# Merge gates as a 2x2 block product with seven products instead of one long product, with the sums of x formed on GpSimd

## The edit

The gates x @ merge_w are written as a 2x2 block product: x in halves of its channels and halves of its tokens, the weights in quadrants by input half and by gate (neighbourhood attention or mLSTM). Each of 16 steps gives 128 channels of both gates for all tokens by seven products, each of eight matmuls of 512 columns and eight of 256. Four sums of x blocks per channel block are formed on GpSimd during the attention stage, and split by ScalarE and VectorE there. Three sums of weights per step are formed by VectorE and one by an adding DMA. The results of the products are combined by ScalarE and VectorE, and the gates are stored to DRAM. The branch outputs y are stored to DRAM as they come, read back in the last gate step, and split there; then the 64 branch units run in one stage after the gates, with the gates read back.

```diff
+BRANCH = [(2 * i + half, branch, kq) for i in range(KB // 2)
+          for half, branch in (((0, 0), (1, 0), (0, 1), (1, 1)) if i == 0 else ((0, 0), (0, 1), (1, 0), (1, 1))) for kq in range(2)]
+LAST_UNIT = [max(n for n, (b, _, _) in enumerate(BRANCH) if b == m) for m in range(KB)]
...
-        xt_hi = sb("xt_hi", [P, KB, S], 32 * K, F32R)
-        xt_lo = sb("xt_lo", [P, KB, S], 64 * K, F32R)
+        x_hl = sb("x_hl", [P, 2, KB, S], 32 * K, F32R)
+        x_free = sb("x_free", [P, 2, KB, S], 32 * K)
+        xt_hi, xt_lo, x_f32 = x_hl[:, 0, :, :], x_hl[:, 1, :, :], x_hl[:, :, :, :].bitcast(F32)
...
+        x_sum = sb("x_sum", [P, 4, 8, 2, 256], 96 * K, F32R)
+        gq = [[sb(f"gq{n}{q}", [P, 8, P], at * K) for q, at in enumerate(row)]
+              for n, row in enumerate(((0, 8, 12, 4), (197, 176, 189, 193)))]
+        gw_tiles = [sb(f"gw{n}", [P, 2, 8, P], at * K, F32R) for n, at in enumerate((16, 24, 160))]
+        y_raw = [sb(f"y_raw{n}", [P, 4, S], at * K) for n, at in enumerate((168, 181, 64, 72))]
...
+        def gw(n):
+            return gw_tiles[0] if n == 0 else gw_tiles[2 - n % 3]
+        def x_op(o, k):
+            if o >= 3:
+                return x_sum[:, o - 3, k, :, :]
+            kb, t = ((k + 8, 0), (k + 8, 1), (k, 0))[o]
+            return x_hl[:, :, kb, t * 256:(t + 1) * 256]
...
+        def gate_bank(step, n):
+            return ((0, 1, 2), (4, 3, 5))[step % 2][n]
...
+            def gate_quadrants(step):
+                for q, last_use in ((0, 4), (3, 5), (1, 6), (2, 6)):
+                    if step == 0:
+                        sp.wait_ge(w_lo_ready, RAW + U_MG - 8 + 2 * ((0, 3, 1, 2).index(q) + 1))
+                    elif step == 1:
+                        if q == 0:
+                            sp.wait_ge(s["xs_lo_done"], FROM["xs_lo_done"] + 8)
+                        elif q == 1:
+                            sp.wait_ge(unit_used, U_MG + HL)
+                        elif q == 2:
+                            sp.wait_ge(s["smx_done"], 16)
+                    else:
+                        sp.wait_ge(s["g_lo"], FROM["g_lo"] + 7 * (step - 2) + last_use + 1)
...
+                    first = C_MERGE + D * (q % 2) + step * P
+                    sp.dma_start(gq[step % 2][q][:, :, :],
+                                 wk[:, 8 * (q // 2):8 * (q // 2) + 8, first:first + P]).then_inc(gq_in[step % 2][q], 16)
...
+            def store_pair(i, pr):
+                pool.wait_ge(s["yna_h"], 2 * i + pr + 2)
+                pool.dma_start(y_dram[:, 8 + 2 * i + pr, :], y_stage[:, :]).then_inc(s["y_stored"], 16)
...
+            def x_sums(k):
+                x7, xr = x_f32[:, :, k, 256:512], x_raw_sums
+                if k:
+                    pool.wait_ge(s["xs_lo_done"], FROM["xs_lo_done"] + k)
+                else:
+                    pool.wait_ge(s["na_v7"], 1)
+                nc.gpsimd.tensor_tensor(xr[:, 0:2, :], x7, x_f32[:, :, k + 8, 256:512], ALU.subtract)
+                xlink(nc.gpsimd.tensor_tensor(xr[:, 2:4, :], x7, x_f32[:, :, k, 0:256], ALU.subtract))
+                nc.gpsimd.tensor_tensor(xr[:, 0, :], xr[:, 0, :], xr[:, 1, :], ALU.add)
+                xlink(nc.gpsimd.tensor_tensor(xr[:, 2, :], xr[:, 2, :], xr[:, 3, :], ALU.add))
+                xlink(nc.gpsimd.tensor_tensor(xr[:, 1, :], xr[:, 0, :], x_f32[:, 0, k, 0:256], ALU.subtract))
+                xlink(nc.gpsimd.tensor_tensor(xr[:, 1, :], xr[:, 1, :], x_f32[:, 1, k, 0:256], ALU.subtract))
+                xlink(nc.gpsimd.tensor_tensor(xr[:, 3, :], xr[:, 1, :], x_f32[:, 0, k + 8, 0:256], ALU.add))
+                nc.gpsimd.tensor_tensor(xr[:, 3, :], xr[:, 3, :], x_f32[:, 1, k + 8, 0:256], ALU.add).then_inc(s["xs_formed"], 1)
...
             for i in range(1, 4):
+                store_pair(i - 1, 0)
                 pool.wait_ge(s["smx_done"], 4 * i)
                 load_table(i)
+                x_sums(3 * i - 3)
+                store_pair(i - 1, 1)
+                for k in range(3 * i - 2, min(3 * i, 8)):
+                    x_sums(k)
...
-            def y_out(i, pr):
+            def y_out(i, pr, bank=4):
                 act.wait_ge(s["ypv_done"], i * 2 + (pr + 1))
-                nc.scalar.activation(by_strip(blk_of(yna_hi, i * 2 + pr)), strips(ps[:, 4, :])[:, :, :, ::-1],
+                act.wait_ge(s["y_stored"], FROM["y_stored"] + 16 * (ML_H + 2 * i + pr))
+                nc.scalar.activation(by_strip(y_stage[:, :]), strips(ps[:, bank, :])[:, :, :, ::-1],
                                      ACT.Copy).then_inc(s["yna_h"], 1)
+            def x_sums_hi(k):
+                act.wait_ge(s["xs_formed"], FROM["xs_formed"] + k + 1)
+                nc.scalar.activation(x_sum[:, :, k, 0, :], x_raw_sums[:, :, :], ACT.Copy).then_inc(s["xs_hi_done"], 1)
...
+            def gate_seed(step):
+                act.wait_ge(s["g_used"], FROM["g_used"] + 7 * step + 1)
+                if step >= 2:
+                    act.wait_ge(s["g_na_sum"], FROM["g_na_sum"] + step - 1)
+                elif step == 0:
+                    act.wait_ge(s["na_qk_done"], 17)
+                nc.scalar.activation(ps[:, gate_bank(step, 1), :], ps[:, gate_bank(step, 0), :], ACT.Copy).then_inc(s["g_seed"], 1)
...
+            def x_sums_lo(k):
+                dve.wait_ge(s["xs_hi_done"], FROM["xs_hi_done"] + k + 1)
+                nc.vector.tensor_tensor(x_sum[:, :, k, 1, :], x_raw_sums[:, :, :], x_sum[:, :, k, 0, :].bitcast(F32),
+                                        ALU.subtract).then_inc(s["xs_lo_done"], 1)
+            def gate_lo(n):
+                dve.wait_ge(s["g_hi"], FROM["g_hi"] + n + 1)
+                if n < 2:
+                    dve.wait_ge(unit_used, U_MG + HL)
+                step, i = divmod(n, 7)
+                src = gate_quad(step, (0, 1, 1, 2, 0, 3, 1)[i])
+                nc.vector.tensor_tensor(gate_part(n, 1), src, gate_part(n, 0).bitcast(F32), ALU.subtract).then_inc(s["g_lo"], 1)
...
+            def gate_form(step, j):
+                q11, q12, q21, q22 = [gate_quad(step, q) for q in range(4)]
...
+                    ins = nc.vector.tensor_tensor(q12, q12, q22, ALU.add)
...
+                    ins = nc.vector.tensor_tensor(q11, q11, q12, ALU.subtract)
...
+                    ins = nc.vector.tensor_tensor(q12, q12, q21, ALU.add)
+                ins.then_inc(s["g_formed"], 1)
...
+            for step in range(KB):
+                for i in range(7):
+                    n = 7 * step + i
+                    if i == 0 and step:
+                        ml_c22(step - 1)
+                    if i == 2 and step:
+                        na_sum(step - 1)
+                    if n:
+                        gate_lo(n)
+                    if i in (1, 2, 3):
+                        gate_form(step, i)
+                    if i == 1 and step:
+                        ml_c12(step - 1)
+                    if i == 2 and step:
+                        ml_sum(step - 1)
+                    do(hooks, n)
...
-                        four_by_one(ub, 12 * half + k, k % 4, KB, ps[:, k // 4, :], xt_hi, xt_lo)
-                        do(hooks, 12 * half + k)
...
+            def gate_block(n, k, part):
+                step, i = divmod(n, 7)
+                bank, a = gate_bank(step, BANK[i]), x_op(OPS[i], k)
+                if part == 0:
+                    return mm(bank_halves(bank), gw(n)[:, 0, k, :], a, start=i < 2 and k == 0, stop=False, skip_group_check=True)
+                return mm(ps[:, bank, 0:256], gw(n)[:, 1, k, :], a[:, 0, :], start=False, stop=k == 7, skip_group_check=True)
+            na_values(3, 0)
+            tail = attend(3, 1, 0)
+            hooks = plus({0: tail[0], 5: tail[4], 10: tail[5]}, {12: [lambda: na_values(3, 1, 6)]})
+            for step in range(KB):
+                for i in range(7):
+                    n = 7 * step + i
+                    pe.wait_ge(s["g_hi"], FROM["g_hi"] + n + 1)
+                    if i == 0:
+                        pe.wait_ge(s["g_na_sum"], FROM["g_na_sum"] + step - 1) if step >= 2 else pe.wait_ge(s["pt_done"], 15) if step \
+                            else pe.wait_ge(s["na_qk_done"], 16)
+                    elif i == 1:
+                        if step == 0:
+                            pe.wait_ge(s["xs_lo_done"], FROM["xs_lo_done"] + 8)
+                        elif step >= 2:
+                            pe.wait_ge(s["g_c12"], FROM["g_c12"] + step - 1)
+                    elif i == 2:
+                        pe.wait_ge(s["g_seed"], FROM["g_seed"] + step + 1)
+                    elif i == 4:
+                        pe.wait_ge(s["g_u2"], FROM["g_u2"] + step + 1)
+                    elif i == 5:
+                        pe.wait_ge(s["g_p5"], FROM["g_p5"] + step + 1)
+                    elif i == 6:
+                        pe.wait_ge(s["g_u3"], FROM["g_u3"] + step + 1)
+                    for part in range(2):
+                        if part:
+                            pe.wait_ge(s["g_lo"], FROM["g_lo"] + n + 1)
```

(174 more changed lines are left out.)

315 lines of the change are left out of this document (192 added, 123 removed).

## The computation

```python
hproj = x @ w_in[l]                                   # 2048 -> 11280 columns
na_qkv, ml_q, ml_k, ml_v, ml_o, ml_gates, merge_g = jnp.split(hproj, IN_SPLIT_POINTS, axis=-1)
y_na = neighborhood_attention(...)                    # 512 x 1024
y_ml = mlstm_branch(...)                              # 512 x 1024
g_na, g_ml = jnp.split(jax.nn.sigmoid(merge_g), 2, axis=-1)   # 512 x 2048 each
mixed = g_na * (y_na @ w_branch_na[l]) + g_ml * (y_ml @ w_branch_ml[l])
x = layer_norm(DEEPNORM_ALPHA * x + mixed @ w_out[l], ln1_g[l], ln1_b[l])
# then a gated convolution block (w_up, w_down) and a second layer norm
```

## The kernel as it stood

| | value |
|---|---|
| time, median of 3 runs | 2763.63 us (2763.36 to 2763.83) |
| span of the profiled execution | 2761.8 us |
| granted TensorE clock, mean | 0.989 of full speed |
| PE busy | 2705.5 us (98%) |
| DVE busy | 1911.9 us (69%) |
| ACT busy | 1298.1 us (47%) |
| POOL busy | 228.5 us (8%) |
| chain that ended last | PE 94%, DVE 4%, ACT 1% |

### One profiled run, no edit

One profiled execution on the slowest core, in us unless ns is written; L12 is line 12 of the kernel. 1 busy time (PEld: TensorE's weight loads), 2 busy tenths in 40 slices (PEclk: granted clock), 3 DMA queues, 4 the chain that ended last, 5 costly groups with the idle time before them and its releaser, 6 DMA issues.

```text
span 2761.8 us, 37351 instructions
## 1 busy us (share of the span) xinstructions
PE 2705.5 (98%) x13541; PEld 2286.8 (83%) x13541; DVE 1911.9 (69%) x2537; ACT 1298.1 (47%) x1791; POOL 228.5 (8%) x300
## 2 busy tenths in 40 slices
PE   9999999999999999999988999999999999999996
PEld 7888888888888888888876888888888888888885
DVE  5465454555443333335898999999999998888788
ACT  4444443443432232223446666666666664444444
POOL 2000001110100000001001111111111101000000
PEclk9999999999999999999997999999999999999998
DMA  5333333332334444447626677777777768457453
GB/s 164 96 88 85 89 90 94 81 87 74 90 84 122 122 125 122 131 135 283 246 84 171 159 216 195 195 190 209 198 203 183 199 184 320 159 209 266 140 204 107
DMA packets 474276, 428.13 MB, mean 155 GB/s; under 512 B 16040, under 2 KB 417756, under 8 KB 469920
## 3 DMA queue, kind: packets, MB, share of 16 engines
q1 hardware_dynamic: 400272, 301.05, 35.7%
q0 software_dynamic: 70688, 120.09, 16.8%
q10 hardware_dynamic: 3184, 5.24, 0.5%
HBM read 362.33 MB, written 64.01 MB: 154 GB/s over the span
## 4 chain that ended last, share of the span: by engine, by line
PE 94%; DVE 4%; ACT 1%; DMA 0%; issue 0%; ACTq 0%; SPq 0%; DVEq 0%
PE ps L2355 20%; PE ps L2039 14%; PE ps L2041 14%; PE ps L2040 14%; PE ps L2357 10%; PE ps L2306 6%; PE ps L2308 6%; PE ps L2307 6%; PE ps L2033 1%; PE ps L2254 1%; DVE aop L1755 1%; PE ps L2234 0%; DVE dw L1602 0%; DVE racc L2011 0%; DMA raw<-in_w_in 0%
## 5 line engine op out<-in xcount | busy, mean ns | idle before, releaser
L1231 DVE TENSOR_TENSOR wlo<-raw,whi 128x512 fp32r<-128x512 f32 x416 | 287.1, 692 | 626.9 <-ACT whi L749 624.1
L2355 PE MATMUL ps<-aop,uw 128*128 128x512 f32 x2408 | 607.9, 394 | 6.8 <-DVE aop L1755 6.2
L749 ACT ACTIVATE whi<-raw 128x512 fp32r<-128x512 f32 x416 | 260.8, 630 | 723.7 <-PE ps L2041 719.7
L2039 PE MATMUL ps<-xt_hi,whi 128*128 128x512 f32 x1408 | 555.0, 394 | 1.3 <-DVE wlo L1231 1.3
L2041 PE MATMUL ps<-xt_hi,wlo 128*128 128x512 f32 x1408 | 549.5, 390 | 0.0
L2040 PE MATMUL ps<-xt_lo,whi 128*128 128x512 f32 x1408 | 549.5, 390 | 0.0
L2355 PEld LDWEIGHTS ps<-aop,uw 128*128 128x128 f32 x2408 | 434.6, 190 | 84.9 <-DVE aop L1755 6.9
L1602 DVE TENSOR_TENSOR uw<-quad,uw 128x1024 fp32r<-128x1024 f32 x301 | 368.0, 1223 | 55.0 <-ACT uw L1017 53.3
L1017 ACT ACTIVATE uw<-quad 128x1024 fp32r<-128x1024 f32 x301 | 318.2, 1057 | 85.2 <-PE ps L2357 75.1
L2357 PEld LDWEIGHTS ps<-aop,uw 128*128 128x128 f32 x2408 | 330.5, 191 | 24.5
L2357 PE MATMUL ps<-aop,uw 128*128 128x256 f32 x2408 | 337.4, 283 | 0.0
(11 more groups left out here) (291 smaller groups left out, 3352.5 us busy)
## 6 DMA issues: line engine op xcount, KB each, us to landing
raw<-in_w_in SPq DMA_DIRECT2D x352, 256.0 KB, 2.8
quad<-in_ffn_w_up SPq DMA_DIRECT2D x172, 512.0 KB, 3.8
region<-in_ffn_w_down SPq DMA_DIRECT2D x32, 1280.0 KB, 9.3
a_dram<-ah SPq DMA_DIRECT2D x20, 1792.0 KB, 9.4
aopb<-a_dram POOLq DMA_DIRECT2D x28, 1280.0 KB, 7.8
quad<-in_ffn_w_up POOLq DMA_DIRECT2D x43, 512.0 KB, 6.8
w_region<-in_w_out SPq DMA_DIRECT2D x16, 1024.0 KB, 8.3
m_dram<-mh POOLq DMA_DIRECT2D x8, 1792.0 KB, 6.8
```

What stands on the lines that cost most here:

```text
L749: nc.scalar.activation(whi[:, k % HL, :], raw[:, k % RAW, :], ACT.Copy).then_inc(w_hi_ready, 1)
L1231: nc.vector.tensor_tensor(wlo[:, k % HL, :], raw[:, k % RAW, :], whi[:, k % HL, :].bitcast(F32), ALU.subtract).then_inc(w_lo_ready, 1)
L2039: mm(o, a_hi, b_hi, start=first, stop=False)
L2355: return mm(ps[:, bank, :], uw[:, n % 3, 0, k, :], a.rearrange("p h t -> p (h t)"), start=i < 2 and k == 0, stop=False, skip_group_check=True)
```

## Timing with the edit

The kernel now needs 1.2% less time.

| | before | after |
|---|---|---|
| time, median of 4 runs | 2763.49 us (2760.87 to 2763.83) | 2729.86 us (2729.35 to 2731.18) |
| ratio, 95% interval | | 0.9881 [0.9867, 0.9895] |
| span of the profiled execution | 2761.8 us | 2728.2 us |
| granted TensorE clock, mean | 0.989 | 0.990 |

A forecast was written before the change was run, and what follows sets the result against it. TensorE was taken to bound the merge and output projection: 2763.6 us before, less 34.6 for 112 products replacing 128 gate units, plus 9.8 for the edges, gave 2738.8; predicted 2738 us, range 2728 to 2754.

The forecast's parts named there:

- the edges: Entry and exit of the gate stage: four unhidden passes of 1.22 us at each edge, 9.8 us added.
- The pace of a product: Merge gates: one product starts every 2.80 us, as its twin in the up projection does; 112 products make 314 us.
- VectorE keeps up: Steady gate steps: VectorE gets fuller, with seven splits and three weight sums per step, but steps run at TensorE's pace.
- The sums on GpSimd: Eight sums of 2560 elements per partition, about 5 us each, hidden by the attention pass.
- The rival: Sums of 15 us or more stall ScalarE; TensorE runs dry about 8 us at each of eight; near 2793 us; slower 0.06.

## Looking back

### Why the prediction was right, and where its sizes were off

The prediction was 2738 us, with a range of 2728 to 2754; measured were 2729.9 us, 33.6 us less than before. That is within 1 us of the prediction's sum without its charge for the edges (2763.6 - 34.6 = 2729.0 us), close to the lower end of the range.

**Main cause.** TensorE sets the end in the merge, and it has less to do there: 112 gate products of 2.79 us instead of 128 gate units of 2.72 us, 312.5 against 348.2 us, 35.7 us less. The stage behind the merge begins 34.0 us earlier; what lies ahead of the merge ends at the same moment, and what lies behind it takes as long as before. Running one product of each step a second time cost 42.3 us (16 x 2.79 = 44.7) and made the kernel slower than before, 2772.2 us. Shortening every product by an eighth took 33.3 us more off, with steps of 17.13 us in which TensorE never paused. So the gain is the eighth product left out: what the seven-product form saves (44.7 us) less what its matmuls cost more per unit of work (128 x 0.07 = 9 us).

**The pace of a product: right.** It was taken from the up projection, 2.80 us; the gates run at 2.79.

**VectorE keeps up: right.** It is busy 73% of the steady gate steps, and 83% when the products were shortened, and in neither did TensorE pause there.

**The edges: the term that was mis-sized.** The prediction charged 9.8 us for four unhidden VectorE passes of 1.22 us at each end of the gate stage. The stage keeps 34 of 35.7 us, so the edges cost under 2 us. The passes are there, but behind TensorE's work: the four splits of y that the first branches need run from 1070.6 to 1078.0 us, under the last products, and TensorE goes over to the branches at 1078.86 without a gap; at the entry there is one wait of 0.86 us. The step that failed is to price an edge by the work that falls on it instead of by the work that the engine ahead can't cover. There is little to spare, though: with products an eighth shorter TensorE waited 2.36 us at the entry and 1.46 us at the exit, and the clock that fell behind the first wait cost some more.

**The sums on GpSimd: right that they are hidden, wrong in size.** A sum takes 8.3 to 9.6 us, where twice the memset's time per element gave 5. There are 6.5 to 23 us between a sum and the ScalarE pass that takes it, so nothing shows. Nor does it matter much where they are made: on VectorE they take 3.9 us each and the kernel took 2732.0 us, 0.9890 [0.9874, 0.9907] of before.

**The rival: a real danger, with a price too high and in the main another mechanism.** It said that a sum of 15 us or more makes TensorE run dry for 8 us at each of the eight, through ScalarE's queue, 64 us. With every sum formed twice, 16 to 19 us each, the kernel lost 12.2 us; with every sum formed three times, 24 to 28 us each, 28.5 us. With the twofold sums the path is not ScalarE's queue: GpSimd's passes then run beside the softmax's division on VectorE, which takes 3.04 instead of 1.14 us; TensorE waits 2.60 us for it in each of three attention passes, and then loses some 1.6 us more each time while its granted clock is down to 0.50. With the threefold sums ScalarE waits 33.8 us in all, yet its queue holds TensorE up only twice, 2.89 us each (5.8 us); five longer waits for the softmax make 13.6 us, and the rest of the 28.5 us, some 9 us, fits the lower granted clock behind these waits (0.91 to 0.96 in four of the six stretches from 560 to 786 us).

My expectation, before the sums were made longer, that the four split weight units in hand would cover late sums failed for the same reason: they cover splits of weights, not a softmax, whose result TensorE needs at a set place in its order.

### What to carry to other kernels

Where one engine is busy throughout a stage, price a change by that engine's work at the pace of a twin in the same trace, and charge edge work only where the engine ahead has nothing left to hide it. Helper work on GpSimd is not free for being off the path: look at what VectorE does in the same microseconds and whether the path needs that. To find how much room is left, shorten the bounding work evenly; cutting one piece out can uncover a copy that this piece had covered.

### What the runs showed of the hardware that was not expected

VectorE and GpSimd slow each other, and not every operation is hit. Lines of the attention stage by group, from the run in which GpSimd formed every sum twice (busy us, mean ns):

```profile
L1493 DVE TENSOR_TENSOR wlo<-raw,whi 128x512 fp32r<-128x512 f32 x75 | 65.2, 870 | 95.7 <-ACT whi L932 95.7
L1737 DVE TENSOR_SCALAR sc<-sc,ssum 128x256 f32<-128x256 f32 x56 | 23.2, 477 | 0.5
L1724 DVE TENSOR_TENSOR sc<-ps,table 128x256 f32<-128x256 f32 x56 | 19.8, 418 | 1.3 <-PE ps L2563 1.3
L1728 DVE TENSOR_TENSOR sc<-sc,namask 128x1024 f32<-128x1024 f32 x14 | 18.6, 1325 | 0.5
L1729 DVE TENSOR_REDUCE smax<-sc 128x4 f32<-128x1024 f32 x14 | 17.1, 1220 | 0.5
```

With the sums on VectorE, and so without GpSimd's sums beside them, the five means were 688, 355, 416, 1225 and 1220 ns. Passes with two inputs in SBUF and the scaling by a scalar got longer; the pass with one input in PSUM and the reduction did not, though six of the 14 reductions ran beside the sums (1.22 us each). GpSimd's 128x512 pass took 1.28 us where it ran freely and up to 2.28 us beside VectorE. Not each meeting costs VectorE: with the sums formed twice the split at 579.70 us took its usual 0.68 us, and there GpSimd's 128x256 pass took 1.26 us instead of 0.73. The Trainium skill, SBUF — State Buffer, section "Who interferes with whom", says that a VectorE instruction contends with GpSimd when it reads two SBUF inputs or runs in a mode that uses both ports, which it lists for tensor_scalar, and not with at most one SBUF input outside such modes, nor in a tensor_reduce; these numbers agree.

TensorE's granted clock fell to 0.50, the level of 1.2 GHz, behind a wait of 2.60 us, and was at 0.99 again in the stretch that begins 4 us after the wait. The Trainium skill, TensorE: Matmul & The Clock Gate, section "What's actually happening", describes the clock as having these two levels, set by how busy TensorE has been recently; the rows agree. A short wait here cost about 1.6 us on top of itself. The 2.36 us wait of the run with shorter products was followed by 0.50 too; the 0.86 us wait of the kernel after left the clock at 1.00.
